# Weights of a trunk's head asked for tile by tile, and its first units three tiles later

### Which function is being tuned?

```python
h = x * rsqrt(mean(x * x) + 1e-6) * pre_norm_w          # (2048, 1024) on each core
qkv, z, b_logit, a_logit = split(h @ w_in)              # 4096, 2048, 16, 16 columns
qkv = silu(causal_depthwise_conv(qkv, conv_w))          # width 4
beta = sigmoid(b_logit)
g = -exp(A_log) * softplus(a_logit + dt_bias)           # summed up in chunks of 64
```

### Which lines change?

The first eight weight tiles are no longer asked for ahead of everything, but one per x tile from tile 3 on, and the four gate tiles from tile 11 on instead of all at tile 2. The first units run from x tile 8 on instead of tile 5, with their taps, silus, carries and squares three tiles later too. The taps of units 6 and 7, the silus of units 5 to 7 and the carries of units 5 to 7 then come after the last x tile, between the gates and masks.

```diff
@@ -414,14 +414,15 @@
             e.wait_ge(S("wbg"), 16)
             for t in range(NT):
                 norm_transposes(t)
-                if t >= 5 and t < 13:
-                    c_half(t - 5, 0)
-                    c_half(t - 5, 1)
+                if t >= 8:
+                    c_half(t - 8, 0)
+                    c_half(t - 8, 1)
                 if t > 0:
                     bg(t - 1)
-                if 10 <= t < 14:
-                    css_one(0, t - 10)
+                if t >= 13:
+                    css_one(0, t - 13)
             bg(NT - 1)
+            css_one(0, 3)
             e.wait_ge(S("graw_ready"), 1)
             gr2 = graw.rearrange("p a b -> p (a b)")
             mm(psum[:, LM, 0:256], Tri, gr2).then_inc(S("cum_done"), 1)
@@ -794,11 +795,12 @@
                 norm_stats(t)
                 if t > 0:
                     norm_copy(t - 1)
-                if t >= 6 and t < 14:
-                    tap3(t - 6)
-                if t >= 8:
-                    silu(t - 8)
+                if t >= 9:
+                    tap3(t - 9)
+                if t >= 11:
+                    silu(t - 11)
             norm_copy(NT - 1)
+            tap3(7)
             f2 = lambda ap: ap.rearrange("p a b -> p (a b)")
             pbg = psum[:, LX, :].rearrange("p (c n) -> p c n", n=32)
             e.wait_ge(S("bg_done"), NT)
@@ -813,6 +815,8 @@
             act(eA, eA, AF.Exp).then_inc(S("ga"), 1)
             e.wait_ge(S("lb_in"), 1)
             act(lb, lb, AF.Ln).then_inc(S("ga"), 1)
+            for u in range(5, 8):
+                silu(u)
             e.wait_ge(S("cum_done"), 2)
             c1, c2 = psum[:, LM, 0:256], psum[:, LM, 256:512]
             act(fl(cg), c1, AF.Copy).then_inc(S("gc"), 1)
@@ -1081,15 +1085,21 @@
                 norm_scale(t)
                 if t == 7:
                     e.wait_ge(S("gcw"), 16)
-                if t >= 7 and t < 15:
-                    tap(t - 7, 2)
-                    tap(t - 7, 1)
-                    tap(t - 7, 0)
+                if t >= 10:
+                    tap(t - 10, 2)
+                    tap(t - 10, 1)
+                    tap(t - 10, 0)
+            tap(6, 2)
+            tap(6, 1)
+            tap(6, 0)
             pbg = psum[:, LX, :].rearrange("p (c n) -> p c n", n=32)
             e.wait_ge(S("beta_done"), 1)
             e.wait_ge(S("dtb"), 16)
             tt(t1, pbg[:, :, 16:32], over_chunks(dtb), ALU.add).then_inc(S("t1_done"), 1)
             e.tensor_scalar(out=lb, in0=beta[:], scalar1=1e-37, scalar2=None, op0=ALU.max).then_inc(S("lb_in"), 1)
+            tap(7, 2)
+            tap(7, 1)
+            tap(7, 0)
             e.wait_ge(S("ga"), 4)
             e.wait_ge(S("t1_done"), 1)
             stt(t1, t1, 0.0, ab, ALU.max, ALU.add).then_inc(S("t1_done"), 1)
@@ -1509,8 +1519,6 @@
                         S(f"wo{h}"), 16)
 
             NE = ALU.not_equal
-            for i in range(8):
-                weights(0, i)
             put(mhalf[:], -0.5)
             put(onec[:], 1.0)
             put(onesF, 1.0)
@@ -1520,23 +1528,26 @@
             e.memset(Mb[:], 0.0).then_inc(S("early"), 1)
             for t in range(NT):
                 inv_rms(t)
-                if t == 2:
-                    for p in range(4):
-                        gate_weights(0, p)
+                if 3 <= t < 11:
+                    weights(0, t - 3)
+                if 11 <= t < 15:
+                    gate_weights(0, t - 11)
                 if t == 4:
                     put(sel[:], 0.0)
                     for a in range(3):
                         pick(sel[:], sel[:], [[-1, 8], [0, 128]], NE, 1.0, -(32 * a), 1)
                 if 5 <= t < 8:
                     level_mask(t - 4)
-                if t >= 8:
-                    carried(t - 8)
-                if 9 <= t < 13:
-                    square(0, t - 9)
+                if t >= 11:
+                    carried(t - 11)
+                if t >= 12:
+                    square(0, t - 12)
             for lv in range(4, 7):
                 level_mask(lv)
             for lv in range(1, 7):
                 level_rows(lv)
+            for u in range(5, 8):
+                carried(u)
             e.memset(emask[:], 0.0).then_inc(S("level_rows"), 1)
             e.wait_ge(S("level_rows"), 1)
             pick(emask[:], emask[:], [[1, 128]], GE, -1.0e30, 0, -1)
```

### Where does the old version spend its time?

One profiled execution on the slowest core, in us unless ns is written; L12 is line 12 of the kernel. 1 busy time (PEld: TensorE's weight loads), 2 busy tenths in 40 slices (PEclk: granted clock), 3 DMA queues, 4 the chain that ended last, 5 costly groups with the idle time before them and its releaser, 6 DMA issues.

```text
span 1710.1 us, 43162 instructions; the slowest of 8 cores (1693.4 to 1710.1 us)
## 1 busy us (share of the span) xinstructions
PE 1510.4 (88%) x13198; PEld 851.8 (50%) x13372; DVE 1048.6 (61%) x1657; ACT 1004.7 (59%) x2352; POOL 950.5 (56%) x1697
## 2 busy tenths in 40 slices
PE   1658899889999898899997779999999999999997
PEld 1335565556656555565555534444444444444443
DVE  1647888888888888798887525553334443344221
ACT  3657899899999899899998724341111111111211
POOL 5657777787777877687777522223433333333233
PEclk9879999999999999999998878889999999999998
DMA  9233100100000102100006154344442221211242
GB/s 203 85 50 51 20 10 3 27 2 3 2 3 2 27 3 33 21 2 3 2 3 84 19 127 124 111 125 95 79 70 40 35 50 25 50 25 26 86 151 108
DMA packets 33533, 84.74 MB, mean 50 GB/s; under 512 B 3872, under 2 KB 4128, under 8 KB 33312
## 3 DMA queue, kind: packets, MB, share of 16 engines
q0 software_dynamic: 20496, 37.82, 14.1%
q1 hardware_dynamic: 12816, 44.15, 7.9%
HBM read 103.00 MB, written 16.78 MB: 70 GB/s over the span
## 4 chain that ended last, share of the span: by engine, by line
PE 54%; ACT 16%; issue 12%; POOL 7%; DVE 6%; DMA 2%; POOLq 1%; ACTq 1%; SPq 0%; DVEq 0%
PE psum L219 53%; ACT L654 3%; ACT ex L654 3%; DVE cacc L996 3%; ACT X L654 2%; ACT oj L654 2%; PE psum L220 2%; DMA AQ<-x 1%; DMA wn<-pre_norm_w 1%; ACT cacc L654 1%; ACT bv L654 1%; POOL qd L1456 1%; ACT vn L654 1%; ACT yT L654 1%; POOL rk L1390 1%
## 5 line engine op out<-in xcount | busy, mean ns | idle before, releaser
L996 DVE SCALAR_TENSOR_TENSOR cacc<-psum,gcw,cacc 128x512 f32<-128x512 f32 x384 | 283.9, 746 | 36.7 <-ACT cacc L654 25.9
L219 PE MATMUL psum<-yT,scwa 128*128 128x512 bf16 x1003 | 225.3, 384 | 2.9 <-ACT yT L963 1.8
L219 PE MATMUL psum<-yT,gw 128*128 128x512 bf16 x1004 | 221.3, 379 | 1.1
L654 ACT ACTIVATE scrB<-psum 128x512 f32<-128x512 f32 x64 | 38.2, 597 | 290.6 <-PE psum L219 290.6
L219 PE MATMUL psum<-hT,yT 128*128 128x512 bf16 x724 | 189.0, 405 | 8.0 <-ACT ex L654 3.0
L996 DVE SCALAR_TENSOR_TENSOR U<-psum,E_l,U 128x512 bf16<-128x512 f32 x192 | 143.2, 746 | 36.2 <-PE psum L219 34.9
L219 PEld LDWEIGHTS psum<-yT,scwa 128*128 128x128 bf16 x1024 | 101.0, 99 | 125.2 <-issue 15.1
L997 DVE TENSOR_TENSOR sc_cu<-psum,scrA 128x512 f32<-128x512 f32 x64 | 44.3, 692 | 191.3 <-PE psum L219 188.3
L219 PEld LDWEIGHTS psum<-yT,gw 128*128 128x128 bf16 x1024 | 100.3, 98 | 120.7
L997 DVE TENSOR_TENSOR Mb<-psum,mask 128x512 bf16<-128x512 f32 x192 | 131.8, 687 | 34.8 <-PE psum L219 34.1
L996 DVE SCALAR_TENSOR_TENSOR sc_t<-sc_cu,sc_cw,sc_t 128x512 f32<-128x512 f32 x128 | 96.2, 751 | 72.6 <-POOL sc_t L1659 66.0
(11 more groups left out here) (167 smaller groups left out, 3544.7 us busy)
## 6 DMA issues: line engine op xcount, KB each, us to landing
xs<-x SPq DMA_DIRECT2D x16, 512.0 KB, 4.5
scwa<-w_sc POOLq DMA_DIRECT2D x32, 256.0 KB, 6.7
mid<-xs SPq DMA_DIRECT2D x16, 512.0 KB, 5.3
xs<-mid SPq DMA_DIRECT2D x16, 512.0 KB, 3.3
gw<-w_sc POOLq DMA_DIRECT2D x32, 256.0 KB, 6.9
out<-xs SPq DMA_DIRECT2D x16, 512.0 KB, 2.7
AQ<-x SPq DMA_DIRECT2D x8, 512.0 KB, 6.5
yT<-x SPq DMA_DIRECT2D x8, 512.0 KB, 8.0
```

Source lines behind the costliest of these rows:

```text
L219: mm = lambda out, l, r, start=True, stop=True: e.matmul(out, lhsT=l, rhs=r, start=start, stop=stop)
L654: act = lambda out, i, f, **kw: e.activation(out=out, in_=i, func=f, **kw)
L996: stt = lambda o, a, s, b, op0, op1: e.scalar_tensor_tensor(out=o, in0=a, scalar=s, in1=b, op0=op0, op1=op1)
```

### How long did it take before?

| what | us |
|---|---|
| median of 3 runs (1708.63 to 1710.6) | 1710.53 |
| the profiled execution | 1711.89 |
| its span, core 2, the slowest of 8 | 1710.1 |
| the other cores' spans | 1693.4 to 1708.1 |
| TensorE busy, 0 to 160 us | 81.89 |
| VectorE, ScalarE, GpSimd busy, 0 to 160 us | 80.80, 90.95, 100.92 |
| TensorE busy, whole span | 1510.4 |

### Faster or slower?

Change in run time: -0.35%.

The changed kernel takes 1702.41 us (median) against 1710.26 us for the kernel before in the same comparison, and the ratio is 0.9965 with a 95% interval of 0.9953 to 0.9978. That is 6.0 us less (3.8 to 8.0), or 7.9 us by the medians. The forecast was 20 us less. The profiled execution took 1701.87 us; its span is 1700.0 us on core 0, its slowest core. Of one experiment (sums a tile further ahead) only one undisturbed time exists, 1691.78 us, so no ratio is given for it.

What follows compares the result with a forecast made beforehand. The head was taken as bound by x tile arrival, then by normed tiles and first units going round the engines. Columns starting near 76 instead of 96 us should carry 20 us to the end: 1690 us, range 1683 to 1702.

Steps and rivals of the forecast that it cites:

- After, the bytes are the same but x comes first: In the head: the same bytes move, but x arrives ahead of most weights, so tile 10 is ready at some 37 us.
- The tiles without units need under 2.5 us of each engine, so they keep up: In the head before tile 10: each tile takes under 2.5 us of any engine, so the engines keep pace with transfers.
- 33 us of transfers ahead of tile 10: Eleven x tiles and the norm weights at 1.7 us each, plus seven weight tiles at 1.8, must arrive before tile 10.
- The transfer sum: Transfers before tile 10: 12 x 1.7 + 7 x 1.8 = 33 us, with start and chain some 37 us.
- Tiles 10 to 15 carry units at the old 4.2 us: Late head: these tiles keep 4.2 us each, putting the last normalisation at about 58 us, 23 earlier.
- The tail, put at 15.4 + 3 us: From last tile to first column work: 15.4 us as before plus 3 us, so columns start near 76 us.
- the forecast's 3 us: Allowance at the head's end for two units' taps, three silus with table loads, and GpSimd's three extra carries and masks.
- What follows is unchanged, so the gain should reach the end: Behind the head: the column work starts earlier but is otherwise unchanged, so the 20 us should reach the end.
- The counterweight named in the forecast: Behind the first units: TensorE, idle longer, gets the low clock for more work, losing every gain: 1716 us; slower 0.04.

### Why was the prediction right in direction and wrong in size?

**The main cause of the outcome** is the order of the transfers. With the weights asked for one per x tile and nothing else changed, the first column work starts at 87.4 us, to the tenth where it starts with the whole change, and the kernel takes 9.9 us less than before (ratio 0.9942). With the units moved and the weights asked for first, it takes as long as before or slightly longer (1.0011). Before, the x of tile 5 was asked for at 16.70 us, behind eight weight tiles and just ahead of four gate tiles, and ScalarE waited 11.49 us for it.

**"After, the bytes are the same but x comes first": right.** The 11.49 us wait is gone, and tile 5 is normalised at 28.4 instead of 39.3 us. The last tile is then 11.7 us earlier and the column work 9.3.

**"The tiles without units need under 2.5 us of each engine, so they keep up" with the transfers: this step failed.** It put tile 10 at 37 us; it came at 47.3. No engine was full, but a tile goes through sum, 1/rms, scale, transpose and copy one after the other, and each engine works its program in order. Two things in that order were overlooked. GpSimd makes a selector ahead of tile 5 and three masks between tiles 5 and 8. The selector had cost nothing while everything waited for the x of tile 5, and now it stands before that tile's 1/rms. With selector and masks moved behind the last tile, tile 5 came at 24.3 and tile 10 at 42.2 us, 5.1 us earlier. And ScalarE sums the squares of tile t only after it has copied tile t-2 and, from tile 10 on, made tap 3 of a unit; ahead of tile 10 it waits 2.52 us for the first unit's eight matmuls, which take 3.62 us together. With the sums a tile further ahead as well, that sum no longer stands behind the tap, and tile 10 came at 39.7 us; tile 9 hardly moved, from 36.9 to 36.7. Of the 10.3 us between forecast and measurement these two account for 7.6.

The 2.7 us that are left were not tested, but they lie in the transfers: in that last run the sum for tile 10 waits for its x (0.80 us on core 0, where it begins at 36.98 us). The forecast's 33 us of transfers ahead of tile 10 have the DMA engines busy throughout. On that core they were busy for 0.88 of the time from 10 to 15 us and 0.54 from 15 to 20 us, which leaves 2.9 us unused; that this is the difference is an estimate.

The Trainium skill says in "PSUM — Partial Sum Buffer", section "Engine vs sequencer instructions", that the queues of ScalarE, VectorE and GpSimd are strictly first in, first out. The trace of the changed kernel agrees: the squares of tile 5 were summed at 23.34 us, and GpSimd began its 1/rms at 28.19 us, behind the selector, while VectorE waited 5.61 us.

**The transfer sum itself was near.** Its 1.7 us per x tile and 1.8 us per weight tile make 3.5 us for a tile with its weights. With the selector and masks later and the sums ahead, the tiles came every 3.3 us, and ScalarE waited 14.1 us for x up to 62 us (core 3). The sum gave a floor, 2.7 us too low at tile 10, and not the active bound.

**"Tiles 10 to 15 carry units at the old 4.2 us": slightly short.** They took 22.3 us instead of 21. Three of these steps have a square in them and take 4.95 to 5.01 us each, where they took 4.51 to 4.66 us with the weights asked for up front and the units in the same place. With only the weights spread the four such steps took 4.95 to 5.02 us, against 4.52 to 4.63 before. Asking for a weight tile costs GpSimd 0.61 us, and it now stands between 1/rms and the squares, in the engine that sets the pace there.

**The tail, put at 15.4 + 3 us, came out near:** 17.4 us on five cores and 19.0 us on three. Two units' taps (4.83 us) come after the last tile, but when they are done VectorE waits another 0.50 us for the gates on core 0, so there they cost nothing. What the forecast's 3 us left out is TensorE: the eight matmuls of the last unit now follow the last tile, on the way to the gates. On the three cores of the longer tail they took 3.10 to 3.30 us, at a granted clock of 0.66 to 0.67 of full speed from 70 to 75 us, and 1.89 us on the other five, at 0.98 to 1.00. Two more table loads of ScalarE, 1.28 us each, came with the silus; one hid, one did not. The Trainium skill, in "ScalarE: Activation LUTs", section "What ACT_TABLE_LOAD costs", gives 1283 ns for a load, which the profile's mean of 1283 ns matches, and some 1380 ns of drain with it, which would make 2.66 us. The traces show no such gap: the silus start 1.29 us after the start of their load, and the load 0.03 us after the end of the work ahead of it.

**"What follows is unchanged, so the gain should reach the end": right to within 1 to 3 us.** The head is 9.3 us shorter and the medians differ by 7.9 us. The ratio gives 6.0 (3.8 to 8.0), since three times of the kernel before lie at 1699.3 to 1703.0 us, where most lie at 1708.4 to 1711.5. With the weights alone, 9.3 us in the head became 9.9 us in the time (6.5 to 13.1). The spans of single cores whose mean granted clock is 0.97 or more compare these more closely: they average 1687.8 us with the whole change, 1686.6 with the weights alone, and before 1696.1 on the chip of the first (four cores of one execution) and 1695.4 on the chip of the second. So 8.3 of the 9.3 us reached the end in one case and 8.8 in the other. What takes the rest, and whether the units' move costs about 1 us behind the head, is not explained. The counterweight named in the forecast, a low clock that takes the whole gain back, did not come. In the head it shows as the 1.6 us in the tails of three cores, and over the whole span cores at a mean granted clock of 0.956 to 0.958 took 1707.4 to 1710.1 us before, and cores at 0.960 to 0.962 take 1697.5 to 1700.0 us now.

**Moving the units, which the forecast took as part of the gain, is worth nothing.** With the weights spread in both cases, the last tile comes 2.5 us earlier by it, the tail is 2.0 us longer on five cores and 3.6 us on three, and the column work starts at 87.4 us either way.

### What carries over to other kernels?

When a stage waits for transfers, ask first for what the chain needs first, and spread the rest over it: that alone gave all of the gain here. Before forecasting the new pace, walk one item through all engines in their program order, with the fill-in work that was put there because the old wait hid it; shares of busy time can't show that bound. Moving work from ahead of the last item to behind it gains only where it then lies in the shade of something: with selector and masks moved there the last tile came 5 us earlier and the column work 1.0 us later.

### What did the runs show that was not expected?

- Transfers that wait behind others wait long: in the kernel before, with the weights asked for first, the x of tile 5 was asked for at 16.70 us and ready at 36.73, 20 us for 512 KB, where the x transfers of that kernel take 6.5 and 8.0 us, the medians of its two groups of eight.
- A weight tile counted as 256 KB took as much of the DMA engines' time (1.8 us) as an x tile of 512 KB (1.7 us). It is read as 512 KB of 32-bit numbers and written as 16-bit ones.
- With the weights asked for first, the arrival of that x can differ between the cores of one run: tile 5 was normalised at 36.0 to 41.9 us when only the units were moved, though at 39.0 to 40.0 us in the kernel before. With only the weights spread it lay between 28.1 and 28.7 us.
